# A mixer and mixture-of-experts layer: input transposed in two halves, first projection with rows outermost, shorter routing chain

### What does this kernel compute?

```python
def adaln(c, w, b):
    mod = jax.nn.silu(c) @ w + b
    shift, scale, gate = jnp.split(mod, 3, axis=-1)
    return shift[:, None], scale[:, None], gate[:, None]

def reference(x, c, ada_w, ada_b, w_in, ...):
    shift, scale, gate = adaln(c, ada_w[l, 0], ada_b[l, 0])
    h = layer_norm(x) * (1.0 + scale) + shift
    y = mixer(h, w_in[l], ...)      # begins with proj = h @ w_in, 1024 x 1024 by 1024 x 4352
    x = layer_norm(ALPHA * x + gate * y, ln_g[l, 0], ln_b[l, 0])
    shift, scale, gate = adaln(c, ada_w[l, 1], ada_b[l, 1])
    h = layer_norm(x) * (1.0 + scale) + shift
    y = moe(h, router_w, router_b, exp_w1[l], exp_w3[l], exp_w2[l])
    x = layer_norm(ALPHA * x + gate * y, ln_g[l, 1], ln_b[l, 1])

def route(ht, router_w, router_b):
    scores = jax.nn.sigmoid(ht @ router_w)
    biased = scores + router_b      # best group of 4 experts by its two best scores,
    ...                             # then the two best experts in it
    return e_idx, w
```

### Which lines change?

- `x` is loaded in one go ahead of the adaLN weights, without a wait for the small loads in between; `onehot`, `relb` and `btab` lie elsewhere.
- The normalisation of `x` goes in two halves of four tiles. TensorE transposes the first half ahead of adaLN pieces 0 and 1, the second half ahead of pieces 2 and 3. ScalarE and VectorE copy the transposed, not yet scaled `x` into a new tile `xTr` in SBUF; when `sscol` is there, ScalarE scales from `xTr`.
- The first chunk of weights is loaded, rounded and split in two halves, and its four groups run together, `k` outermost, in four PSUM banks.
- The routing chain has a prefix sum in three steps in place of seven and more, both choices in one operation, slot and rank in one number, and reads PSUM directly.

The diff, cut to its core:

```diff
-        onehot = at("onehot", 40, [NBUCKET, TAB])
-        relb = at("relb", 45, [NBUCKET, 12])
-        btab = at("btab", 46, [12, TAB])
+        onehot = at("onehot", 144, [NBUCKET, TAB])
+        relb = at("relb", 149, [NBUCKET, 12])
+        btab = at("btab", 150, [12, TAB])
+        xTr = at("xTr", 40, [P, NK, S])
...
+            if ci == 0:
+                return [(v[:, 4 * f:4 * f + 4, :], w_rows[:, 4 * f:4 * f + 4, c0:c0 + 256]) for f in (1,)]
             return [(v[:, :, :], w_rows[:, :, c0 + i * 256:c0 + (i + 1) * 256])]
+
+        def raw_bank(q):
+            return bank(1 + q % 6)
+
+        def raw_dst(q):
+            return xTr[:, q % NK, (q // NK) * 512:(q // NK) * 512 + 512]
+
+        def raw_taken(q):
+            if q < 8:
+                return "a", q + 1
+            return ("v", (q - 8) // 2 + 1) if q % 2 else ("a", 8 + (q - 8) // 2 + 1)
 
...
-            load_x(0)
-            load_x(1)
-            sp.wait_ge(small_in, 112)
-            load_x(2)
-            load_x(3)
-            load_ada(0)
+            for i in range(4):
+                load_x(i)
+            for ch in range(4):
+                load_ada(ch)
             sp.wait_ge(btab_ev, 3)
             sp.dma_start(bias_d.ap(), btab[:, :]).then_inc(btab_out, 16)
-            load_ada(1)
-            load_ada(2)
-            load_ada(3)
             for ci in range(2):
                 sp.wait_ge(ada_mm, ci + 1)
+                if ci == 0:
+                    sp.dma_start(WR[0][:, 0:1024].rearrange("p (k n) -> p k n", k=4),
+                                 w_rows[:, 0:4, COL_K:COL_K + 256]).then_inc(w0_in, 16)
                 load_chunk(ci)
...
-            act.wait_ge(ln0, 25)
-            nc.scalar.activation(rstd[:, :], rstd[:, :], ACT.Sqrt).then_inc(ln0_sq, 1)
+            for hf in range(2):
+                act.wait_ge(ln0, 18 * hf + 13)
+                nc.scalar.activation(rstd[:, 4 * hf:4 * hf + 4], rstd[:, 4 * hf:4 * hf + 4], ACT.Sqrt).then_inc(ln0_sq, 1)
+                for q in range(8 * hf, 8 * hf + 8, 1 + hf):
+                    act.wait_ge(xt_mm, q + 1)
+                    nc.scalar.copy(raw_dst(q), raw_bank(q)).then_inc(xt_raw["a"], 1)
             def high(ci):
                 chunk_in(act, ci)
                 if ci >= 2:
...
                 nc.scalar.copy(WH[ci % 2][:, :], WR[ci % 2][:, :]).then_inc(w_hi, 1)
 
 
+            def high_first(f, signal):
+                act.wait_ge(*((slot_in["R0"], 16) if f else (w0_in, 16)))
+                nc.scalar.copy(WH[0][:, f * 1024:(f + 1) * 1024], WR[0][:, f * 1024:(f + 1) * 1024]).then_inc(signal, 1)
+
+            high_first(0, w0_hi)
+            act.wait_ge(xt_raw["v"], 4)
             act.wait_ge(ss_one, 2)
             for k in range(NK):
-                act.wait_ge(xt_mm, k + 1)
                 if k >= 2:
                     act.wait_ge(h_split, split_by(k - 2))
-                nc.scalar.activation(hraw[:, k % 2, :], ps[:, (1 + 2 * (k % 3)) * BANK:(3 + 2 * (k % 3)) * BANK],
-                                     ACT.Identity, bias=sscol[:, k:k + 1], scale=sscol[:, 8 + k:9 + k]).then_inc(xt_a, 1)
+                nc.scalar.activation(hraw[:, k % 2, :], xTr[:, k, :], ACT.Identity, bias=sscol[:, k:k + 1], scale=sscol[:, 8 + k:9 + k]).then_inc(xt_a, 1)
                 if k % 2:
                     act.wait_ge(xt_a, k + 1)
                     nc.scalar.copy(hTh[:, k, :], hraw[:, k % 2, :]).then_inc(h_cast, 1)
-                if k == 4:
-                    high(0)
+                if k == 1:
+                    high_first(1, w_hi)
 
             high(1)
...
+            def ln_stats(t):
+                dve.wait_ge(x_in[t // 2], 16)
+                if t >= 2:
+                    dve.wait_ge(ln0, ln_at(t - 2))
+                for hf in range(2):
+                    v.bn_stats(stat[:, t % 2, 6 * hf:6 * hf + 6], xs[:, t, hf * 512:(hf + 1) * 512]).then_inc(ln0, 1)
+                dve.wait_ge(ln0, ln_at(t) - 1)
+                v.bn_aggr(mv[:, t, :], stat[:, t % 2, :]).then_inc(ln0, 1)
+
+            def ln_at(t):
+                return 18 * (t // 4) + 3 * (t % 4 + 1)
+
+            def ln_eps(hf):
+                dve.wait_ge(ln0, 18 * hf + 12)
+                v.tensor_scalar(rstd[:, 4 * hf:4 * hf + 4], mv[:, 4 * hf:4 * hf + 4, 1], EPS, None, ALU.add).then_inc(ln0, 1)
+
+            def ln_apply(hf):
+                dve.wait_ge(ln0_sq, hf + 1)
+                v.reciprocal(rstd[:, 4 * hf:4 * hf + 4], rstd[:, 4 * hf:4 * hf + 4]).then_inc(ln0, 1)
+                dve.wait_ge(ln0, 18 * hf + 14)
+                for t in range(4 * hf, 4 * hf + 4):
+                    v.tensor_scalar(xs[:, t, :], xs[:, t, :], mv[:, t, 0:1], rstd[:, t:t + 1], ALU.subtract, ALU.mult).then_inc(ln0, 1)
+
+            def raw_take():
+                for q in range(9, 16, 2):
+                    dve.wait_ge(xt_mm, q + 1)
+                    v.tensor_copy(raw_dst(q), raw_bank(q)).then_inc(xt_raw["v"], 1)
+
+            for t in range(4):
+                ln_stats(t)
+            ln_eps(0)
...
+            ln_apply(0)
+            for t in range(4, NT):
+                ln_stats(t)
+            ln_eps(1)
...
+            ln_apply(1)
+            raw_take()
...
+            def low_first(f, taken_, signal):
+                dve.wait_ge(taken_, 1)
+                part = slice(f * 1024, (f + 1) * 1024)
+                v.tensor_tensor(WL[0][:, part], WR[0][:, part], WH[0][:, part].bitcast(F32), ALU.subtract).then_inc(signal, 1)
+
+            low_first(0, w0_hi, w0_lo)
             for k in range(NK):
                 dve.wait_ge(xt_a, k + 1)
                 if k % 2:
...
                     v.tensor_copy(hTh[:, k, :], hraw[:, k % 2, :]).then_inc(h_split, 1)
                     dve.wait_ge(h_split, split_by(k) - 1)
                 v.tensor_tensor(hTl[:, k, :], hraw[:, k % 2, :], hTh[:, k, :].bitcast(F32), ALU.subtract).then_inc(h_split, 1)
-                if k == 5:
-                    low(0)
+                if k == 1:
+                    low_first(1, w_hi, w_lo)
 
             low(1)
...
-            first_max(oh[0][:, :, :], t0[:, :, :], NE, rev[:, 0:NE])
-            ro(v.scalar_tensor_tensor(t0[:, :, :], oh[0][:, :, :], -2e30, t0[:, :, :], ALU.mult, ALU.add))
-            first_max(oh[1][:, :, :], t0[:, :, :], NE, rev[:, 0:NE])
-
-            ro(v.tensor_tensor(t1[:, :, :], oh[0][:, :, :], oh[1][:, :, :], ALU.add))
-            ro(v.memset(Mex[:, 0, :], 0.0))
-            for t in range(1, NT):
-                ro(v.tensor_tensor(Mex[:, t, :], Mex[:, t - 1, :], t1[:, t - 1, :], ALU.add))
-            ro(v.tensor_tensor(nb_[:, :], Mex[:, NT - 1, :], t1[:, NT - 1, :], ALU.add))
+            first_max(oh[:, 0], t0[:, :, :], NE, rev[:, 0:NE])
+            ro(v.scalar_tensor_tensor(t0[:, :, :], oh[:, 0], -2e30, t0[:, :, :], ALU.mult, ALU.add))
+            first_max(oh[:, 1], t0[:, :, :], NE, rev[:, 0:NE])
+
+            ro(v.tensor_tensor(scan[0][:, 4:, :], oh[:, 0], oh[:, 1], ALU.add))
+            MASK_READY[0] = q[0]
+            for z, step in enumerate((1, 2, 4)):
+                src, dst = scan[z % 2], scan[(z + 1) % 2]
+                if z == 1:
+                    dve.wait_ge(rank_mm, 1)
+                ro(v.tensor_tensor(dst[:, 4:, :], src[:, 4:, :], src[:, 4 - step:4 + NT - step, :], ALU.add))
             RANK_READY[0] = q[0]
-            dve.wait_ge(rank_mm, 1)
-            ro(v.tensor_copy(rank[:, :, :].rearrange("p t e -> p (t e)"), bank(0, P)))
-            dve.wait_ge(rank_mm, 2)
-            ro(v.tensor_copy(cnt[:, :], bank(1, NE)))
+            dve.wait_ge(rank_mm, 3)
 
             c3 = c8[:, 0:NE * 8].rearrange("p (e j) -> p e j", j=8)
-            ro(v.tensor_scalar(mul8[:, :], iota[:, 0:8], 128.0, None, ALU.mult))
-            ro(v.tensor_tensor(c3, cnt[:, :].unsqueeze(2).to_broadcast([P, NE, 8]),
+            ro(v.tensor_tensor(c3, bank(1, NE).unsqueeze(2).to_broadcast([P, NE, 8]),
                                mul8[:, :].unsqueeze(1).to_broadcast([P, NE, 8]), ALU.is_gt))
             ro(v.tensor_reduce(nb_[:, :], c3, AX, ALU.add))
             bg = big[:, 0:NE, :]
             ro(v.tensor_tensor(bg, before[:, :, :], nb_[:, :].unsqueeze(1).to_broadcast([P, NE, NE]), ALU.mult))
             ro(v.tensor_reduce(pst[:, :], bg, AX, ALU.add))
-            ro(v.tensor_tensor(pen[:, :], pst[:, :], nb_[:, :], ALU.add))
-            for k in range(2):
-                ro(v.tensor_tensor(t1[:, :, :], oh[k][:, :, :], rank[:, :, :], ALU.mult))
-                ro(v.tensor_reduce(Rk[:, k, :], t1[:, :, :], AX, ALU.add))
-                ro(v.tensor_tensor(t1[:, :, :], oh[k][:, :, :], b3(pst[:, :], NE), ALU.mult))
-                ro(v.tensor_reduce(Pk[:, k, :], t1[:, :, :], AX, ALU.add))
-
-            c4 = c8[:, :].rearrange("p (a j) -> p a j", j=8)
+            ro(v.scalar_tensor_tensor(base_rank[:, :, :], b3(pst[:, :], NE), 128.0, bank(0, P).rearrange("p (t e) -> p t e", t=NT),
+                                      ALU.mult, ALU.add))
```

(118 more changed lines are left out.)

### What did one profiled run look like?

One profiled execution on the slowest core, in us unless ns is written; L12 is line 12 of the kernel. 1 busy time (PEld: TensorE's weight loads), 2 busy tenths in 40 slices (PEclk: granted clock), 3 DMA queues, 4 the chain that ended last, 5 costly groups with the idle time before them and its releaser, 6 DMA issues.

```text
span 1474.6 us, 19390 instructions
## 1 busy us (share of the span) xinstructions
PE 1311.8 (89%) x6536; PEld 1038.5 (70%) x6536; DVE 918.5 (62%) x1396; ACT 681.2 (46%) x1070; POOL 109.4 (7%) x86
## 2 busy tenths in 40 slices
PE   3699999999997888999999962999999999999962
PEld 0478988888884555778878852777777777777730
DVE  5411111110115776666678878899999999999948
ACT  0411111122125766860021011788888888888722
POOL 0000000000000000000000000111111111111055
PEclk9899999999997999999999975999999999999986
DMA  9401022133238651003453275969961656196163
GB/s 348 164 29 58 29 58 57 50 108 100 80 106 316 240 179 58 2 30 101 128 195 115 110 280 200 364 219 394 399 241 56 225 199 249 56 375 231 60 218 138
DMA packets 115054, 241.98 MB, mean 164 GB/s; under 512 B 15876, under 2 KB 45316, under 8 KB 112952
## 3 DMA queue, kind: packets, MB, share of 16 engines
q1 hardware_dynamic: 98408, 195.99, 37.4%
q0 software_dynamic: 6192, 22.55, 4.5%
q10 hardware_dynamic: 10400, 22.71, 4.0%
HBM read 198.16 MB, written 43.06 MB: 164 GB/s over the span
## 4 chain that ended last, share of the span: by engine, by line
PE 81%; DVE 11%; DMA 3%; issue 2%; ACT 2%; ACTq 0%; SPq 0%; DVEq 0%; POOL 0%; POOLq 0%
PE ps L1356 19%; PE ps L1358 19%; PE ps L1357 19%; PE ps L1610 4%; PE ps L1614 3%; PE ps L1611 3%; PE ps L1424 2%; PE ps L1489 2%; PE ps L1449 1%; DMA A<-in_ada_w_dram 1%; DVE hh L1272 1%; PE ps L1600 1%; PE ps L1409 1%; PE ps L1475 1%; PE ps L1329 1%
## 5 line engine op out<-in xcount | busy, mean ns | idle before, releaser
L1253 DVE TENSOR_TENSOR RL<-EXP,RH 128x1024 fp32r<-128x1024 f32 x312 | 367.6, 1219 | 10.2 <-ACT RH L814 7.9
L814 ACT CAST RH<-EXP 128x1024 fp32r x312 | 325.4, 1051 | 77.6 <-PE ps L1358 38.8
L924 DVE TENSOR_TENSOR WL<-WR,WH 128x2048 fp32r<-128x2048 f32 x21 | 48.1, 2291 | 241.3 <-ACT WH L688 241.3
L1356 PE MATMUL ps<-hTh,WH 128*128 128x512 f32 x480 | 187.9, 392 | 6.5 <-ACT hraw L696 6.5
L1357 PE MATMUL ps<-hTh,WL 128*128 128x512 f32 x480 | 187.6, 391 | 0.0
L1358 PE MATMUL ps<-hTl,WH 128*128 128x512 f32 x480 | 187.5, 391 | 0.0
L1356 PE MATMUL ps<-RH,xTh 128*128 128x512 f32 x416 | 163.0, 392 | 4.1 <-DVE RL L1253 4.1
L1358 PE MATMUL ps<-RL,xTh 128*128 128x512 f32 x416 | 162.8, 391 | 0.0
L1357 PE MATMUL ps<-RH,xTl 128*128 128x512 f32 x416 | 162.7, 391 | 0.0
L1356 PEld LDWEIGHTS ps<-hTh,WH 128*128 128x128 f32 x480 | 90.7, 189 | 25.5 <-ACT hraw L696 6.7
L1357 PEld LDWEIGHTS ps<-hTh,WL 128*128 128x128 f32 x480 | 90.7, 189 | 18.9
(11 more groups left out here) (293 smaller groups left out, 2224.5 us busy)
## 6 DMA issues: line engine op xcount, KB each, us to landing
EXP<-in_exp_w_dram SPq DMA_DIRECT2D x45, 2048.0 KB, 11.5
A<-in_ada_w_dram SPq DMA_DIRECT2D x8, 2048.0 KB, 10.1
WR<-in_w_in_dram SPq DMA_DIRECT2D x15, 1024.0 KB, 5.7
expert_rows<-ysb ACTq DMA_DIRECT2D x26, 512.0 KB, 4.5
gates<-gst ACTq DMA_DIRECT2D x32, 256.0 KB, 2.0
A<-in_ada_w_dram SPq DMA_DIRECT2D x8, 1024.0 KB, 10.6
expert_rows<-zero1k SPq DMA_DIRECT2D x4, 2048.0 KB, 18.6
gin<-gates SPq DMA_DIRECT2D x32, 256.0 KB, 2.9
```

Of the source, the lines that this page charges most:

```text
L814: nc.scalar.copy(RH[ch % 4][:, :], EXP[:, bass.ds(off + ch * 1024, 1024)]).then_inc(chunk_hi, 1)
L924: v.tensor_tensor(WL[ci % 2][:, :], WR[ci % 2][:, :], WH[ci % 2][:, :].bitcast(F32), ALU.subtract).then_inc(w_lo, 1)
L1253: v.tensor_tensor(RL[ch % 4][:, :], EXP[:, bass.ds(off + ch * 1024, 1024)], RH[ch % 4][:, :].bitcast(F32), ALU.subtract).then_inc(chunk_lo, 1)
L1356: mm(out_, lh, rh, start=first, stop=False)
```

### How fast was the old version?

| what | value |
|---|---|
| median of three runs | 1476.11 us |
| the profiled execution's own time | 1476.72 us |
| its span in the trace | 1474.6 us |
| TensorE (PE) busy | 1311.8 us, 89% of the span |
| VectorE (DVE) busy | 918.5 us, 62% |
| ScalarE (ACT) busy | 681.2 us, 46% |
| PE's share of the chain that ended last | 81% |
| DVE's share of that chain | 11% |

### Faster or slower?

The edit hardly moved the run time (-0.34%).

Nine runs of the changed kernel gave 1469.06 to 1474.74 us, median 1472.2 us; nine of the kernel before, measured beside them, 1474.79 to 1478.56, median 1476.6. The ratio is 0.9966, 95% interval 0.9956 to 0.9977: 5.0 us faster (3.4 to 6.5), where 17.7 were forecast. The time lies above the forecast range.

A forecast was written before the change was run, and what follows sets the result against it. Two serial stretches, the front before the first projection matmul and VectorE's routing chain, were taken to bound the kernel where the change acts. Gains of 14 + 3.7, about 17.7 us off 1476.1, gave 1458.5 us, 8 in 10 between 1453.5 and 1466.

The forecast's parts named there:

- the front: Stretch up to the first projection matmul at 61.33 us: that matmul starts 13 to 14 us earlier, counted as 14 us.
- the routing: Routing chain on VectorE: fewer prefix additions and picks, PSUM copies and block count shortened, together about 3.7 us less.
- That TensorE starts the projection 3.3 us behind scale and shift: Front: the first projection matmul needs only one slice scaled (1.20 us) and split (about 2 us) after scale and shift.
- not starved by the splitting: First projection: ScalarE and VectorE need about 1.7 us a slice, TensorE's twelve matmuls 2.8 us, so TensorE is kept fed.
- the 0.23 of the forecast: First projection: each of TensorE's twelve matmuls per slice takes 0.23 us, 2.8 us together.
- That scale and shift stay where they are, within 3 us: Front: earlier adaLN requests against transposes waiting for small loads, bias table and normalisation, taken as cancelling within 3 us.
- the transposes standing ahead of the adaLN products: Front: transposes before pieces 0 and 2 delay TensorE, taken as cancelled within 3 us by earlier adaLN weight requests.
- that of the prefix additions: Routing: seven prefix additions of 0.17 us become three of about 0.3; 0.9 us in the sum.
- The PSUM copies: Routing: two PSUM copies shortened, a term of 0.6 us in the sum.
- the picks: Routing: eight operations of 0.29 us that pick rank and block become three; 1.4 us in the sum.
- the block count: Routing: the block count shortened, a term of 0.6 us in the sum.
- The strongest way to the other side: Front: small loads held up behind x make all adaLN products some 17 us late, about 1479 us; slower had chance 0.02.

### Why was the prediction wrong in size?

The forecast was faster by 17.7 us, 14 of it in the front and 3.7 in the routing; measured were 5.0 us (ratio 0.9966, interval 0.9956 to 0.9977), and 7.1 in the spans of the two traces. The main cause of the outcome is that the change lets the small loads (relative bias, one-hot table, identity and others, on a queue of 0.68 MB in 2,048 packets) run against all of `x` and the 8 MB of adaLN weights. They land at 26.9 us and not at 11.4, and the whole front now hangs on them: scale and shift stand 9.2 us later, which uses up most of the 13.6 us that the earlier transposes and the order of rows outermost gain behind them. With only the wait for the small loads put back, so that two of the four loads of `x` and all adaLN weights are requested after them, they land at 11.6 us and the kernel takes 1464.88 us, ratio 0.9913: 7.8 us come back.

- **That TensorE starts the projection 3.3 us behind scale and shift: right.** It was 3.5 us in the trace, and 17.1 before: 13.6 us gained there. TensorE was not starved by the splitting: it waits once, 3.7 us, for the first slice. Its first matmuls took 0.43 us and not the 0.23 of the forecast, at a granted clock of 0.50, but they did so before the change too. With the wait back and the first chunk in groups of columns again, the kernel's ratio was 0.9946 (0.9928 to 0.9963) and not 0.9913 (0.9892 to 0.9935): some 4.9 us of those 13.6 belong to rows outermost, 6.1 by the traces from the start of the scaling to the first attention matmul. The rest, by which the transposes are done before scale and shift, was not run alone.
- **That scale and shift stay where they are, within 3 us, since earlier requests and added waits cancel: this is the step that failed.** They moved from 44.2 to 53.4 us, 9.2 later, which leaves 4.4 of the 13.6 at the first projection matmul (61.33 to 56.89). The forecast noted that the small loads would share the queues with all of `x`, and did not work out what that costs. The kernel before, with that wait taken out and all of `x` and the adaLN weights requested at once, shows the cost alone: the small loads land at 26.3 us, scale and shift stand at 51.2, and it takes 1485.68 us, ratio 1.0052 (1.0033 to 1.0071), 7.7 us slower. What the late loads hold up is above all VectorE, whose program waits for all of them ahead of the normalisation (in the changed kernel ahead of all but the statistics of the first half of `x`). In the changed kernel it stood idle for 13.9 us there, though the last load of `x` had landed by 17 us, and then the statistics and scaling of the second half of `x` (34.9 to 44.3 us) are in the chain that ends last. In the kernel before without the wait, TensorE had finished all adaLN products by 39.8 us and waited 10.0 us for VectorE.
- **That the transposes standing ahead of the adaLN products might cost by themselves:** they cost little once the small loads are early. With the wait back, TensorE waits for the adaLN weights again (4.5 us in two waits), and scale and shift stand at 46.0 us, 1.8 later than before the change; the last of these weights landed 1.7 later (40.6 and 38.9).
- **The routing: right in kind, 0.6 us too large.** Forecast 3.7 us; the trace shows 3.1 (25.3 to 22.2 us from the last router matmul to the index table), and the new chain alone in the kernel before has ratio 0.9979 (0.9966 to 0.9992), 3.1 us (1.2 to 5.0). The term that was mis-sized is the first of its sum, that of the prefix additions: 0.9 us were forecast, and the stretch from the sum of both choices to the last rank product shrank by 0.2, from 3.2 to 3.0 us, since the first rank product on TensorE now stands between two of the three steps. The PSUM copies, with a small product moved out of the chain, gave 0.7, the picks 1.6 and the block count 0.6 us.
- **The strongest way to the other side, the small loads held up behind `x`, is the one that came about,** at 9 us and not the 17 that it was given, and it was left out of the sum and the range. The loads land 15.5 us later, but before the change scale and shift had waited for the last adaLN weights (38.9 us) and not for them, so that part of it is slack. The view of DMA queues before the change, up to 12.5 us, held the numbers for an estimate (packets, MB, busy share):

```profile
q1 hardware_dynamic: 551, 2.13, 51.3%
q10 hardware_dynamic: 2048, 0.68, 28.6%
```

  Over 16 engines that is 128 small packets for each. If each of them has to let a large packet pass first, they last as long as 128 large packets do, and the changed order supplies enough of those. A packet of `x` is 3.9 KB (2.13 MB in 551), 0.15 us at one sixteenth of the 406 GB/s that the kernel before moved between 12.5 and 40 us; 128 of them are 20 us, behind a start at 3 to 4. That gives a landing at 23 to 24 us as an estimate. Its condition, turns by packet, is an assumption there: the rows of the kernel before do not show it, and the changed kernel does.

That turns are by packet, and not by byte, is shown twice. In the changed kernel 785 small and 790 large packets moved between 12.5 and 27.5 us. And with the changed kernel's order kept but `c` loaded in 128 packets in place of 1,024 (the adaLN rows laid out to match), the small loads landed at 18.1 us and not at 26.9, the first projection matmul started 7.4 us earlier (49.53 in place of 56.89), and the ratio was 0.9891 (0.986 to 0.9921) against 0.9966, for a change that moves the same bytes. The Trainium skill has the turns by packet on its page "DMA: Bandwidth & Descriptors", section "Queues, rings and completion order"; the counts agree with it.

One thing stays open: the traces differ by 7.1 us and the timed runs by 5.0. The profiled execution of the changed kernel was one of the fastest of nine (1469.62 us, median 1472.2); what the slower ones did differently isn't in a trace. A single trace is that uncertain too: two traces of kernels with the same code behind the index table differ there by up to 3.1 us.

### What carries over to other kernels?

A wait on a load queue can be a priority: before taking one out, count the packets of the queue that it protects, not the bytes, and look at who hangs on the last of them. Here 4 KB loaded as 1,024 packets of 4 bytes were half of the small queue's packets, beside large transfers; one contiguous run for each partition took 8.8 us off the landing of the last small load without any wait. And a late small input is expensive where the program of an engine waits for it ahead of work that doesn't need it: the normalisation on VectorE, which reads none of the small tables, stood behind the wait for them, and so did TensorE's adaLN products in the changed kernel. Moving the normalisation ahead of that wait was not run, so what it would give is open.

### What was unexpected of the hardware?

TensorE's clock at the start: in the run with the wait put back the granted clock in one adaLN piece was 1.00 and in the next 0.53, after TensorE had waited 2.3 us for its weights. The stretches of the two pieces, of the first twelve projection matmuls and of those after them (stretch, length, busy time of TensorE, its weight loads, VectorE, ScalarE and GpSimd with the number of instructions, then clock, DMA share and GB/s):

```profile
36.40:38.40 2.00, 1.93 (x17) 0.42 (x16) 0.69 (x1) 0.26 (x1) 0.00 (x0) 1.00 1.00 410
40.60:44.20 3.60, 3.58 (x16) 0.60 (x16) 0.00 (x0) 1.04 (x1) 0.00 (x0) 0.53 1.11 351
49.50:54.40 4.90, 4.90 (x12) 3.87 (x13) 4.61 (x5) 4.81 (x6) 0.00 (x0) 0.51 0.92 276
54.50:70.00 15.50, 15.50 (x70) 12.78 (x69) 9.20 (x8) 8.25 (x7) 0.00 (x0) 1.00 0.01 3
```

The wait by itself does not settle it. In the run that besides had the columns outermost, with the same program up to there, TensorE waited 2.1 us ahead of the same piece and kept the full clock:

```profile
40.00:42.00 2.00, 1.92 (x16) 0.42 (x16) 0.00 (x0) 0.47 (x1) 0.00 (x0) 1.00 1.10 348
```

Sixteen products took 1.9 us at the full clock of 2.4 GHz and 3.6 us near 1.2 GHz; the projection began at the lower one in this run, before the change (0.50 from 61.3 to 65.8 us) and after it (0.50 from 56.9 to 61.5 us) alike, so that it is no part of the difference. In the changed kernel, where all weights had landed and the last two pieces ran on without a gap right after the transposes, the 32 products of both took 3.6 us together, at 1.00.
